# First modulation computed in two feature halves, with eight units of the input projection between them

## The diff under test

The column blocks of `w_ada` are read in the order shift of features 0 to 1023, scale of features 0 to 1023, then shift and scale of features 1024 to 2047, so the first four sets of the modulation become five. After round 15 the first half is turned, stored and applied to the first eight feature blocks. The units of the projection are renumbered: units 0 to 3 and 4 to 7 use the first half of the features for the first two column blocks, units 8 to 11 and 12 to 15 the second half. Units 0 to 7 are loaded and multiplied among rounds 16 to 31; the matmuls that only kept TensorE occupied there (`warm_pe`) are gone. Rounds 16 to 31 land in other buffers than the ring: eight of them (four in `araw`, two each in `proj` and `xacc`), and from load 48 on the four of `proj` and `xacc`. Load 38 is the first that writes over normed input in `xacc` and waits for four turns (`s_tp`). The squares, sums and scaling of the input norm move from VectorE to ScalarE. The powers of the block step move behind the windows, and the table of reads is built in six pieces between the low parts of the units. The numbers of the later sets are shifted by one, which the cut below leaves out.

```diff
--- before.py
+++ after.py
@@ -239,16 +239,21 @@
 
 
 
-    PE_PAIRS = (0, 1, 2, 3, 4, 5, 6, 7, 8, 9, 12, 13, 14)
-    PE_SETS = ((0, 4, 1), (4, 2, 1), (6, 4, 1), (10, 3, 2))
-    SET_BANKS = ((6, 7), (6, 7), (6, 7), (7, 7))
+    PE_PAIRS = (0, 2, 1, 3, 4, 5, 6, 7, 8, 9, 12, 13, 14)
+    PE_SETS = ((0, 2, 1), (2, 2, 1), (4, 2, 1), (6, 4, 1), (10, 3, 2))
+    SET_BANKS = ((6, 6), (7, 7), (6, 7), (6, 7), (7, 7))
     R_FFN, R_CHUNK = 80, 88
     SLOT_USES = (8, 22)
+    second_tiles = [araw[:, j].rearrange("p a b -> p (a b)") for j in range(4)] \
+        + [proj[:, t, 0:1024] for t in range(TT)] + [xacc[:, t, 0:1024] for t in range(TT)]
 
     def slot(m):
 
+        if m < 32:
+            return start_slots[:, m % 8], s_slot[m % 8], 16 * (m // 8 + 1)
         if m < 64:
-            return start_slots[:, m % 8], s_slot[m % 8], 16 * (m // 8 + 1)
+            k = m % 8 if m < 48 else 4 + m % 4
+            return second_tiles[k], s_slot[m % 8], 16 * (m // 8 + 1)
         if m < 160:
             k = m - 64
             b = k % 8
@@ -269,8 +274,12 @@
             pair, kt = PE_PAIRS[m // 16], m % 16
             w, c = (dram["w_ada"][0], pair) if pair < 12 else (dram["ada_w_2"][0], pair - 12)
             t, landed, _ = slot(m)
-            if 8 <= m < 64 or 72 <= m < 160:
+            if 8 <= m < 48 or 72 <= m < 160:
                 sp.wait_ge(s_aused, (m - 8) // 2 + 1)
+            elif 48 <= m < 64:
+                sp.wait_ge(s_aused, (m - 4) // 2 + 1)
+            if m == 38:
+                sp.wait_ge(s_tp, 4)
             elif 160 <= m < 176:
                 sp.wait_ge(s_aused, 77 + (m - 160) // 4)
             elif m >= 176:
...
-    def first_store_dve(dve, c0, c1, piece):
-
-        cs = slice(c0, c1)
-        dve.wait_ge(s_atr, piece)
-        nc.vector.tensor_tensor(modc[:, 0:32].rearrange("p (r c) -> p r c", c=8)[:, :, cs],
-                                psum[:, 8 - piece, 0:32].rearrange("p (r c) -> p r c", c=8)[:, :, cs],
+    def first_store_dve(dve, half):
+
+        dve.wait_ge(s_atr, half + 1)
+        cols8 = slice(8 * half, 8 * half + 8)
+        nc.vector.tensor_tensor(modc[:, 0:32].rearrange("p (r c) -> p r c", c=16)[:, :, cols8],
+                                psum[:, 6 + half, 0:16].rearrange("p (r c) -> p r c", c=8),
                                 cols[:, COLS["bada"].start:COLS["bada"].start + 32]
-                                .rearrange("p (r c) -> p r c", c=8)[:, :, cs], ALU.add).then_inc(s_mcol, 1)
-
-    def first_scale_dve(dve, c0, c1, piece):
-
-        dve.wait_ge(s_mcol, piece)
-        for v in range(2):
-            cs = slice(8 * v + c0, 8 * v + c1)
-            chd[0](nc.vector.scalar_tensor_tensor(out=mscale[:, cs], in0=modc[:, 16 + cs.start:16 + cs.stop], scalar=1.0,
-                                                  in1=cols[:, COLS["n1"].start + cs.start:COLS["n1"].start + cs.stop],
-                                                  op0=ALU.add, op1=ALU.mult))
+                                .rearrange("p (r c) -> p r c", c=16)[:, :, cols8], ALU.add).then_inc(s_mcol, 1)
+        dve.wait_ge(s_mcol, half + 1)
+        n1 = COLS["n1"].start + 8 * half
+        chd[0](nc.vector.scalar_tensor_tensor(out=mscale[:, cols8], in0=modc[:, 16 + 8 * half:24 + 8 * half], scalar=1.0,
+                                              in1=cols[:, n1:n1 + 8], op0=ALU.add, op1=ALU.mult))
         chd[0].wait()
 
...
@@ -510,9 +511,29 @@
                                                   ALU.subtract, ALU.mult)
             ins.then_inc(s_xn, 1)
 
+    def first_squares_act(act):
+
+        act.wait_ge(s_x, 16)
+        for t in range(TT):
+            ins = nc.scalar.activation(xn[:, t], x[:, t], ACT.Square, accum_out=ms[:, t])
+        ins.then_inc(s_fun, 1)
+
+    def first_mean_dve(dve):
+
+        dve.wait_ge(s_fun, 5)
+        nc.vector.tensor_scalar(ms[:], ms[:], 1.0 / D, LN_EPS, ALU.mult, ALU.add).then_inc(s_st, 1)
+
+    def first_norm_act(act):
+
+        act.wait_ge(s_rs, 1)
+        for t in range(TT):
+            nc.scalar.activation(xn[:, t], x[:, t], ACT.Copy, scale=rstd[:, t]).then_inc(s_xn, 1)
+
     def norm_pool(pool, k):
         pool.wait_ge(s_st, k + 1)
         nc.gpsimd.tensor_tensor(rstd[:], ms[:], mhalf[:, 0:2].unsqueeze(2), ALU.pow).then_inc(s_rs, 1)
+
+    FIRST_BANKS = (5, 6)
 
     def turn_pe(pe, k, xn, kn, r0=0, r1=8, banks=(4, 5)):
         pe.wait_ge(s_xn, 2 * kn + 1)
...
@@ -724,21 +753,23 @@
                     ch.wait()
             V.tensor_copy(neg[:, h:h + 1], W[:, 0, 16 * h, 0, 0:1]).then_inc(s_W, 1)
 
-    def reads_dve(dve, ch):
+    def reads_dve(dve, ch, b, part):
 
         V = nc.vector
-        dve.wait_ge(s_cneg, 1)
-        dve.wait_ge(s_xn, 2)
-        for b in range(2):
-            g = slice(16 * b, 16 * b + 16)
-            ar, ai = (apow[:, q, g].unsqueeze(3).broadcast_to([P, 16, 4, 2 * GCH]) for q in range(2))
-            cr, cn = (cpad[:, q, g].unsqueeze(2).broadcast_to([P, 16, 4, 2 * GCH]) for q in range(2))
+        g = slice(16 * b, 16 * b + 16)
+        ar, ai = (apow[:, q, g].unsqueeze(3).broadcast_to([P, 16, 4, 2 * GCH]) for q in range(2))
+        cr, cn = (cpad[:, q, g].unsqueeze(2).broadcast_to([P, 16, 4, 2 * GCH]) for q in range(2))
+        if part == 0:
+            dve.wait_ge(s_cneg, 1)
+            dve.wait_ge(s_xn, 2)
             ch(V.tensor_tensor(ct[b][:, 0], ai, cn, ALU.mult))
             ch(V.tensor_tensor(ctmp, ar, cr, ALU.mult))
             ch.wait()
+        if part == 1:
             ch(V.tensor_tensor(ct[b][:, 0], ct[b][:, 0], ctmp, ALU.add))
             ch(V.tensor_tensor(ct[b][:, 1], ar, cn, ALU.mult))
             ch.wait()
+        if part == 2:
             ch(V.tensor_tensor(ctmp, ai, cr, ALU.mult))
             ch.wait()
...
@@ -1220,17 +1254,31 @@
 
     def in_evac(act, o):
         c = IN_ORDER[o]
-        act.wait_ge(s_mm, U_IN + UPC * (o + 1))
+        act.wait_ge(s_mm, U_IN + (12 + 4 * o if o < 2 else UPC * (o + 1)))
         if o in (2, 4):
             act.wait_ge(s_L, o // 2)
         nc.scalar.copy(proj[:, :, c * CW:(c + 1) * CW], psum[:, IN_BANK[o]:IN_BANK[o] + 2]).then_inc(s_inev, 1)
 
+    def in_unit(n):
+
+        if n < 2 * UPC:
+            return n // 4 % 2, n % 4 + 4 * (n // UPC)
+        return n // UPC, n % UPC
+
     def in_load(sp, n):
-        c = IN_ORDER[n // UPC]
-        load(sp, U_IN + n, w_rows(dram["w_in"][0], 2 * (n % UPC), 2)[:, :, c * CW:(c + 1) * CW])
+        o, j = in_unit(n)
+        c = IN_ORDER[o]
+        load(sp, U_IN + n, w_rows(dram["w_in"][0], 2 * j, 2)[:, :, c * CW:(c + 1) * CW])
 
     def in_mult(pe, n):
-        o, j = n // UPC, n % UPC
+        o, j = in_unit(n)
+        if n < 8:
+            if n < 4:
+                pe.wait_ge(s_hl, n + 1)
+            if n % 4 == 0:
+                pe.wait_ge(s_bt4, 8 + 2 * n)
+        elif n < 12:
+            pe.wait_ge(s_hl, n - 3)
         if j == 0 and o >= 2:
             pe.wait_ge(s_inev, o - 1)
             if o == 6:
@@ -1241,11 +1289,30 @@
         c, j = n // 4, n % 4
         load(sp, U_GLU + n, w_rows(dram["ssm_w_glu"][0], 2 * j, 2)[:, :, c * CW:(c + 1) * CW])
 
+    def first_sp(sp):
+        slots_sp(sp, 4, 36)
+        sp.wait_ge(s_ktp, 1)
+        sp.wait_ge(s_wt, 8)
+        in_load(sp, 0)
+        slots_sp(sp, 36, 40)
+        in_load(sp, 1)
+        slots_sp(sp, 40, 44)
+        in_load(sp, 2)
+        slots_sp(sp, 44, 48)
+        in_load(sp, 3)
+        slots_sp(sp, 48, 50)
+        sp.wait_ge(s_ktp, 2)
+        sp.wait_ge(s_wt, 16)
+        in_load(sp, 4)
+        slots_sp(sp, 50, 52)
+        in_load(sp, 5)
+        slots_sp(sp, 52, 56)
+        in_load(sp, 6)
+        slots_sp(sp, 56, 64)
+        in_load(sp, 7)
+
     def in_sp(sp):
-        for n in range(8 * UPC):
-            if n in (0, 4):
-                sp.wait_ge(s_ktp, 1 + n // 4)
-                sp.wait_ge(s_wt, 8 + 2 * n)
+        for n in range(8, 8 * UPC):
             in_load(sp, n)
             if n == 48:
                 sp.wait_ge(s_y, 1)
@@ -1276,13 +1343,10 @@
             nc.tensor.matmul(psum[:, bank, 0:127], ones[:], cols[:, 0:127], start=True, stop=True)
 
     def in_pe(pe):
-        warm_pe(pe, 5, 3)
-        for n in range(43):
-            if n < 8:
-                pe.wait_ge(s_hl, n + 1)
+        for n in range(8, 43):
             in_mult(pe, n)
-            if n < 6:
-                turn_pe(pe, 0, xn, 0, n + 2, n + 3)
+            if n < 10:
+                turn_pe(pe, 0, xn, 0, n - 2, n - 1)
             for b in range(2):
                 if n == 12 + 8 * b:
                     u_turn_pe(pe, b)
...
@@ -3142,8 +3200,8 @@
         sp.dma_start(pre[:, 1024:3072].rearrange("p (r n) -> p r n", r=2), dram["b_pad"].rearrange("r p n -> p r n")).then_inc(s_b, 16)
         slots_sp(sp, 0, 4)
         sp.dma_start(x[:], dram["x"][0].rearrange("(t p) n -> p t n", p=P)).then_inc(s_x, 16)
```

(180 more changed lines are left out.)

12 lines of the change are left out of this document (6 added, 6 removed).

## The computation

```python
cond = jax.nn.silu(c)                                   # (1, 2048)
mod = cond @ w_ada[i] + b_ada[i]                        # w_ada: 2048 x 12288, f32
shift1, scale1, gate1, shift2, scale2, gate2 = jnp.split(mod, N_MOD, axis=-1)
h = _modulate(_rms(x, norm1_w[i]), shift1, scale1)      # y * (1 + scale) + shift
proj = h @ w_in[i]                                      # w_in: 2048 x 4096, f32
u, q, k, v = jnp.split(proj, splits, axis=-1)
y_ssm = _s5_mixer(u, ...)                               # needs tables built from ssm_a, ssm_b, ssm_c, ssm_log_dt
y_att = _dilated_attention(q, k, v, q_norm_w, k_norm_w)
```

## Where the time went without the edit

| what | before |
|---|---|
| time, median of 3 runs | 2437.28 us (2436.25 to 2437.7) |
| profiled execution: time, span of the core | 2436.91 us, 2435.1 us |
| TensorE busy in the span | 2370.2 us (97%) |
| VectorE, ScalarE, GpSimd busy | 1652.5 us (68%), 1035.9 us (43%), 232.5 us (10%) |
| chain of waits that ended last: TensorE, VectorE, DMA, ScalarE | 88%, 4%, 3%, 2% |
| of that chain the matmuls of the modulation rounds (L301) | 3% |
| of that chain the loads of `w_ada` into the ring of eight | 2% |

### Profiler output for the unedited kernel

One profiled execution on the slowest core, in us unless ns is written; L12 is line 12 of the kernel. 1 busy time (PEld: TensorE's weight loads), 2 busy tenths in 40 slices (PEclk: granted clock), 3 DMA queues, 4 the chain that ended last, 5 costly groups with the idle time before them and its releaser, 6 DMA issues.

```text
span 2435.1 us, 38223 instructions
## 1 busy us (share of the span) xinstructions
PE 2370.2 (97%) x15612; PEld 2036.8 (84%) x15612; DVE 1652.5 (68%) x1845; ACT 1035.9 (43%) x1366; POOL 232.5 (10%) x204
## 2 busy tenths in 40 slices
PE   5999999999999999999999999999999999999996
PEld 1688775569888999888998888888889999999995
DVE  8755644456888888887678567555667576667558
ACT  2444864224334434343443455444534333334342
POOL 0139800011000000000020100000004000000000
PEclk8999999999999999999999999999999999999998
DMA  9944479997999999998554764334454567677652
GB/s 386 352 156 156 156 278 382 402 373 277 351 353 354 371 345 346 343 346 299 174 176 143 225 177 139 106 105 133 151 174 130 166 217 243 231 251 243 182 172 113
DMA packets 257856, 589.21 MB, mean 242 GB/s; under 512 B 22673, under 2 KB 30097, under 8 KB 256401
## 3 DMA queue, kind: packets, MB, share of 16 engines
q1 hardware_dynamic: 257680, 586.76, 69.7%
HBM read 584.59 MB, written 2.10 MB: 241 GB/s over the span
## 4 chain that ended last, share of the span: by engine, by line
PE 88%; DVE 4%; DMA 3%; ACT 2%; issue 1%; POOL 1%; SPq 0%; DVEq 0%; ACTq 0%
PE psum L218 13%; PE psum L220 13%; PE psum L219 12%; PE psum L231 12%; PE psum L232 12%; PE psum L233 12%; PE psum L301 3%; DMA start_slots<-in_w_ada 2%; PE psum L2703 1%; PE psum L2027 1%; DVE wlo L207 1%; PE psum L795 1%; DMA araw<-in_w_ada 1%; PE psum L527 1%; PE psum L1869 1%
## 5 line engine op out<-in xcount | busy, mean ns | idle before, releaser
L207 DVE TENSOR_TENSOR wlo<-raw,whi 128x1024 fp32r<-128x1024 f32 (+2 forms) x720 | 879.6, 1236 | 515.1 <-ACT whi L201 513.0
L201 ACT CAST whi<-raw 128x1024 fp32r<-128x1024 f32 (+2 forms) x720 | 736.8, 1030 | 932.5 <-PE psum L220 468.1
L231 PE MATMUL psum<-hh,whi 128*128 128x256 f32 x2176 | 608.2, 280 | 0.9 <-ACT powers L2579 0.5
L232 PE MATMUL psum<-hh,wlo 128*128 128x256 f32 x2176 | 601.6, 276 | 0.0
L233 PE MATMUL psum<-hl,whi 128*128 128x256 f32 x2176 | 601.5, 276 | 0.0
L231 PEld LDWEIGHTS psum<-hh,whi 128*128 128x128 f32 x2176 | 408.8, 188 | 1.8 <-ACT powers L2579 0.8
L232 PEld LDWEIGHTS psum<-hh,wlo 128*128 128x128 f32 x2176 | 409.0, 188 | 0.3
L233 PEld LDWEIGHTS psum<-hl,whi 128*128 128x128 f32 x2176 | 408.8, 188 | 0.0
L218 PE MATMUL psum<-whi,hh 128*128 128x512 f32 (+1 forms) x720 | 287.7, 400 | 2.6 <-POOL hl L554 1.3
L220 PE MATMUL psum<-whi,hl 128*128 128x512 f32 (+1 forms) x720 | 280.0, 389 | 0.0
L219 PE MATMUL psum<-wlo,hh 128*128 128x512 f32 (+1 forms) x720 | 278.3, 387 | 0.0
(11 more groups left out here) (412 smaller groups left out, 2998.7 us busy)
## 6 DMA issues: line engine op xcount, KB each, us to landing
araw<-in_ada_w SPq DMA_DIRECT2D x132, 512.0 KB, 6.1
raw<-in_w_in_fourier SPq DMA_DIRECT2D x128, 512.0 KB, 4.2
raw<-in_w_ffn_gate SPq DMA_DIRECT2D x88, 512.0 KB, 9.7
raw<-in_w_ffn_up SPq DMA_DIRECT2D x88, 512.0 KB, 7.6
raw<-in_w_ffn_down SPq DMA_DIRECT2D x88, 512.0 KB, 10.5
raw<-in_w_in_attn SPq DMA_DIRECT2D x88, 512.0 KB, 4.3
araw<-in_w_ada SPq DMA_DIRECT2D x80, 512.0 KB, 7.8
start_slots<-in_w_ada SPq DMA_DIRECT2D x64, 512.0 KB, 8.0
```

The costliest lines, as they stand in the source:

```text
L201: nc.scalar.copy(whi[:, u % SPLITS, 0:kn, 0:w], raw[:, u % RING, 0:kn, 0:w]).then_inc(s_hi, 1)
L207: nc.vector.tensor_tensor(wlo[:, u % SPLITS, 0:kn, 0:w], raw[:, u % RING, 0:kn, 0:w], whi[:, u % SPLITS, 0:kn, 0:w].bitcast(F32), ALU.subt ...
L231: nc.tensor.matmul(o, h, mh[:, kt + k], start=(kt + k == 0 and f % 2 == 0), stop=False)
L232: nc.tensor.matmul(o, lw, mh[:, kt + k], start=False, stop=False)
```

## Timing with the edit

Run time went up by 0.52%.

| | before | changed |
|---|---|---|
| median | 2437.49 us (4 runs) | 2450.55 us (4 runs, 2449.21 to 2451.78) |
| ratio, 95% interval | | 1.0052 [1.0039, 1.0064] |
| profiled execution: span | 2435.1 us | 2449.8 us |

What follows compares the result with a forecast made beforehand. Loads were taken to bound the start until the last round, TensorE the rest. Unit 8 at 117.5 us plus 5 and some 2 of idle queue gave 124.5; less 1 for turns, a 6.4 us gain: 2431 us, range 2424 to 2438.

Steps and rivals of the forecast that it cites:

- 5 at the wait for the fourth turn: Load 38 waits for the turn behind unit 0, from about 66 to 70 us: about 5 us of idle queue.
- some 2 later: After that turn, only four buffers and the fourth projection load's wait for the second table sum: some 2 us more.
- The first term: Loading up to unit 8: with a full queue, round 31 ends near 108.5 and unit 8 starts near 117.5 us.
- The second, the idle queue: Load queue before the last round: about 5 us idle at the fourth turn and some 2 us later.
- The third: Behind the start of unit 8: two turns left between later units cost 1 us.
- The rival that was named: Before unit 8: four-buffer queue gaps idle TensorE, its clock falls, eight units take 5.6 us each; about 2445 us, slower 0.11.
- VectorE had room for the low parts: On VectorE, which ended its tables at 92.8 and idled 8.29 us: without the norm, room for the low parts.
- the 14 us that a full queue was to give: Start of unit 8: near 117.5 instead of about 131.9 us if the queue stays full, a gain of 14 us.

## Afterwards

### Why the prediction was wrong

The forecast was 2431 us, a gain of 6.4 us; measured were 2450.55 us, a loss of 13.1.

**The main cause.** In the changed kernel the queue of loads stands idle. Between 60 us and the last round of the modulation it moved 261 GB/s, where the kernel before moved 408; against 409 GB/s, 26.5 us of loading are lacking. Three things stop it: a load that lands on normed input waits until four blocks of that input are turned, a projection load waits for the second half of a table sum on TensorE, and the last sixteen loads of `w_ada` share four buffers. The last round came at 133.17 us instead of 98.55, and the ninth unit of the projection (unit 8, after the change the first on the second half of the features) at 144.6 instead of 131.9 us: 12.7 of the 14.7 us by which the profiled executions differ. With the first of those waits taken away, eight buffers instead of four to the end, and the projection load that waits put behind two more loads, and no matmuls added, that unit started at 130.7 and the kernel took 2437.82 us, the time of before within its interval (1.0006 [0.9996, 1.0015]). With the queue left as it was and the clock of TensorE raised to about the same level by added matmuls (0.93 from 60 us to the last round, against 0.94 in that kernel), the kernel took 2447.2 us. So the idle queue is shown to be the cause; what each of the three waits costs by itself is not.

**The step that failed is a term of the sum.** The sum was: 117.5 us for unit 8 if the queue never stops, plus 7 us of idle queue (5 at the wait for the fourth turn, some 2 later), plus 1 us for two turns further on. The first term holds as far as the runs go: over seven kernels, unit 8 less the lacking time lay between 116.1 and 119.5, but none of them had a full queue. The second, the idle queue, was 26.5 instead of 7, and those 19.5 us are nearly all of the 20.1 us by which unit 8 missed its forecast of 124.5. The third measured 2 us, the whole difference from unit 8 to the end, in one execution of each kernel; that the two turns make it is not shown.

Its parts: from 60 to 80 us, where the queue waits 10.7 us for the turn, 9.9 us are lacking instead of 5. The loads already issued ran out near 66, as forecast, but the fourth turn ended at 72.5 instead of 70, and from 60 to 66 us the loads moved only 273 GB/s: the first projection load had waited 5.2 us, until 60.1, for the first table sum, a wait without a term in the sum. From 90 to 110 us 11.3 us are lacking, where "some 2" had been put down. Load 48, the first on the ring of four, waited until 93.4 for round 22; with eight buffers it would have needed only round 20. Right behind it the fifth projection load (the prediction calls it the fourth) waited until 103.0 for the second table sum. The rest is from 110 us on, where two loads go out at a time and TensorE waits up to 3.00 us for the loads of a round. The shortest load from that line took 3.6 us from issue to landing, as the view of that issue's line in the changed kernel ends (all of its loads in the kernel):

```profile
DMA to landing us min/median/max: 3.6/8.6/18.5
```

At 409 GB/s its 512 KB are 1.28 us. The other 2.3 us, an estimate from these two figures, are hidden only where other loads move meanwhile. The Trainium skill, in "DMA: Bandwidth & Descriptors" under "Anatomy of one DMA", states a fixed part of about 2.0 us for each load beside bytes over 436 GB/s, fitted for loads issued from GpSimd; by that an estimate for this load is 3.2 us, and the 3.6 us measured here on the SyncE queue are near it.

**Why the term was so far off.** Each wait was priced alone, at the full clock, with the next one starting from an undisturbed state. But the waits feed each other: a late load idles TensorE, the round that releases a buffer comes later, and the next load is issued later still. A lower clock can lengthen this: with the second table sum moved ahead in one piece it ran at a clock of 0.50 to 0.53, and the load behind it waited 25 us. The waits also stand in series: with the wait for the fourth turn taken away alone, 10.7 us of waiting, only 4.4 us less of loading were lacking, unit 8 came 3.1 us earlier and the time did not measurably change (2449.91 us). Part of the idle time moved on to the next waits of the in-order queue.

**The rival that was named** was gaps in a queue of four buffers and a falling clock, with eight units at 5.6 us, at about 2445 us. Its gaps came true, its price did not: only two of the eight units took near 5 us in the changed kernel (4.9 and 4.7), the others 2.8 to 3.5, which is about 5 us in all over the forecast 2.8 us each and not 22. The loss came from the missing loading; that 2445 lies as near as it does is in part luck. The clock is a part of it, not the root: after TensorE had waited 3.34 and 1.55 us the granted clock was 0.56 from 80 to 90 us, mostly the lower of its two levels, 1.2 and 2.4 GHz. With 20 idle matmuls in the waiting times it rose from 0.84 to 0.93 over the stretch, but 25.7 us of loading were still lacking, and the time was only 3.4 us lower (2447.2 us), which the intervals do not separate from no change. The Trainium skill, in "TensorE: Matmul & The Clock Gate" under "Loop structure matters more than you think", warns of a loop in which TensorE waits for a load between its matmuls and turns cold; the 0.56 here agrees.

**What held.** The kernel before was bound by its loads until the last round, and by TensorE behind it: from unit 8 to the end both kernels need nearly the same, 2303.2 and 2305.2 us. VectorE had room for the low parts, as forecast: TensorE waited for it once, 0.88 us. This holds for a queue that stands idle; in the kernel with two of the waits eased and the loads reordered TensorE waited 2.9 us for one low part, and loads waited 13.5 us for others. And the halves can start early: unit 0 ran at 69.0 us instead of 105.4. But with seven loads more to bring ahead of the last round TensorE also has more to do between the rounds, and there it is close to full: even with all three waits eased the kernel took 2434.04 us, 0.9993 [0.9983, 1.0002] of before, with 10.2 us of loading lacking and TensorE busy for 54.47 of 57.91 us at a clock of 0.88. Whether the 14 us that a full queue was to give can be had on this kernel was not shown.

### What to carry to other kernels

Where a stretch is bound by its loads, price a change there by the idle time that it brings to the load queue: list each wait ahead of an issue in program order, ask what stands ahead of its release on the other engine, and count how many loads are still in flight when it begins. Work that is moved ahead of the step that frees a buffer delays the loads behind it, and fewer buffers make that a cost at once. The length of a wait of an in-order queue is not what taking it away returns: here 10.7 us of waiting gave 3.1 us at the next stage and no time that could be measured.

### What the runs showed of the hardware

The 64 short matmuls of the table sum (32 columns each) took 7.9 us in three pieces between rounds and units. In one piece behind a round that had waited 1.87 us, and that already ran at the lower clock (1.93 us instead of 1.06), they took 13.86 us, with the granted clock at 0.50 to 0.53 from 80 to 100 us. In the kernel with all three waits eased they took 9.34 us.

In neither of these two kernels did TensorE pause within the table sum. In the second, TensorE was busy without a break from 74 to 90 us; the granted clock was 1.00 from 74 to 84 and 0.50 from 84 to 90, so it fell in the middle of the table sum, to the lower of its two levels, with no wait in front. The changed kernel shows the same on a smaller scale: behind its piece of 32 such matmuls the next round took 1.94 us instead of 1.06, although TensorE had not waited. So a wait for a load is not the only thing that the clock falls behind: here it also fell while TensorE counted as busy with these short matmuls. That had not been expected; what the clock goes by is not shown by these runs.
